# Other PSUM banks and another block order around a down projection, and ScalarE's copies moved ahead of its exponentials

### What does this kernel compute?

```python
def conv_ffn(h, w_up, dw_w, dw_b, w_down):           # FFN_DIM = 2816
    u = causal_dwconv(h @ w_up, dw_w) + dw_b
    a, v = jnp.split(u, 2, axis=-1)
    return (jax.nn.silu(a) * v) @ w_down             # the down stage

def even_mixer(h, ...):                              # layer 0
    ...
    oa = dense_gqa_attention(qa, ka, va) * jax.nn.silu(ga)
    ob = mla_attention(q_lat, q_rope, ckv, k_rope, w_uv) * jax.nn.silu(gb)
    return jnp.concatenate([oa, ob], axis=-1) @ w_out   # the units "eout"

def odd_mixer(h, ...):                               # layer 1
    qc, kc, vc, gc = jnp.split(h @ w_in, ...)        # the units "oq", "ok", "ov", "og"
    oc = windowed_sink_attention(qc, kc, vc, sink, slopes)
    return (oc * jax.nn.silu(gc)) @ w_out            # the units "oout"

for layer in range(2):
    shift, scale, gate = jnp.split(silu(c) @ ada_w[layer] + ada_b[layer], 3, axis=-1)
    h = rms_norm_2(x, norm_w[layer]) * (1 + scale) + shift
    x = x + gate * (even_mixer if layer == 0 else odd_mixer)(h, ...)
```

### What does the change do?

The down stage's units 0 and 1 first add to banks 2, 3 and 7, and then to 6, 4, 5, 1 and 0; the wait for the modulation sums goes from the head of the stage to the first block of bank 4. Of the last four units, the first three add to banks 0 and 1 before the fourth is waited for. The output units from the fourth on take banks from a pool of their own. In both attention loops ScalarE's copies stand ahead of the exponentials.

```diff
-EOUT_BANKS = (0, 1, 2)
+EOUT_BANKS, EOUT_REST = (0, 1, 2), (3, 0, 1, 2)
...
             LATE = FC - 4
-            pe.wait_ge(*dve_did.at(("ada", ADA_UP - 1)))
-            for i in range(FC):
-                u = UNIT[("down", i)]
-                pe.wait_ge(w_split.sem, u + 1)
+
+            def down_rows(i):
+                pe.wait_ge(w_split.sem, UNIT[("down", i)] + 1)
                 pe.wait_ge(*dve_did.at(("fa", i)))
-                for n in (2, 3, 6, 7, 4, 5, 1, 0) if i < LATE else ():
-                    if i == 0:
-                        bank.take(pe, (n,), ("down", n))
+
+            for part in (2, 3, 7), (6, 4, 5, 1, 0):
+                for i in range(2):
+                    down_rows(i)
+                    for n in part:
+                        if n == 4 and i == 0:
+                            pe.wait_ge(*dve_did.at(("ada", ADA_UP - 1)))
+                        if i == 0:
+                            bank.take(pe, (n,), ("down", n))
+                        m = down_block(i, n)
+                    if n == 0:
+                        m.then_inc(*unit_done.up(UNIT[("down", i)]))
+            for i in range(2, LATE):
+                down_rows(i)
+                for n in (2, 3, 7, 6, 4, 5, 1, 0):
                     m = down_block(i, n)
-                if i < LATE:
-                    m.then_inc(*unit_done.up(u))
+                m.then_inc(*unit_done.up(UNIT[("down", i)]))
...
+            for i in range(LATE, FC - 1):
+                down_rows(i)
+                for n in range(2):
+                    down_block(i, n)
+            down_rows(FC - 1)
             for n in range(DC):
-                for i in range(LATE, FC):
+                for i in range(LATE if n >= 2 else FC - 1, FC):
                     m = down_block(i, n)
...
             for i in range(len(eout), DC):
-                unit("eout", i, src=e_parts)
+                unit("eout", i, src=e_parts, pool=EOUT_REST)
...
+                if 2 <= i < n + 2:
+                    ab_copy(i - 2)
                 if i < n:
                     ab_exp(i)
-                if 2 <= i < n + 2:
-                    ab_copy(i - 2)
...
+                if 2 <= i < n + 2:
+                    c_copy(i - 2)
                 if i < n:
                     c_exp(i)
-                if 2 <= i < n + 2:
-                    c_copy(i - 2)
```

### What does the profiler show before the change?

How to read it: one execution, slowest core, us unless ns; L and a number is a source line. 1 busy time by engine, 2 the same in 40 slices (tenths; PEclk the granted TensorE clock), 3 DMA queues, 4 the chain that set the end, 5 groups by cost and what they waited for, 6 DMA issues and landing times. The chain is left out here.

```text
span 1365.3 us, 19690 instructions
## 1 busy us (share of the span) xinstructions
PE 1316.9 (96%) x7254; PEld 1036.5 (76%) x7254; DVE 820.5 (60%) x1586; ACT 440.2 (32%) x948; POOL 637.6 (47%) x523
## 2 busy tenths in 40 slices
PE   7999999999999999999999999999999999999996
PEld 5897766688888888888788788876556788767675
DVE  4898689914554777777572456535655254156643
ACT  4201455523122112222110332255656122244521
POOL 5865222246676666666576365532000365622230
PEclk9999999999999999999999989999999999999998
DMA  5622110112343455555543124211000123211111
GB/s 177 239 68 77 32 41 24 46 62 83 103 169 123 169 187 200 199 186 191 178 155 95 44 93 152 88 47 32 0 1 1 62 83 93 93 38 41 32 47 62
DMA packets 37522, 130.24 MB, mean 95 GB/s; under 512 B 4544, under 2 KB 4800, under 8 KB 37184
## 3 DMA queue, kind: packets, MB, share of 16 engines
q1 hardware_dynamic: 26640, 93.11, 21.3%
q10 hardware_dynamic: 10800, 35.98, 7.1%
HBM read 126.98 MB, written 2.10 MB: 95 GB/s over the span
## 5 line engine op out<-in xcount | busy, mean ns | idle before, releaser
L1044 POOL TENSOR_TENSOR wlo<-raw,whi 128x1024 fp32r<-128x1024 f32 x171 | 417.0, 2438 | 14.3
L1040 POOL TENSOR_TENSOR whi<-raw,ones 128x2 fp32r<-128x2 f32 x171 | 40.9, 239 | 677.5 <-DMA raw<-in_w 677.5
L461 PE MATMUL bank<-ysplit,whi 128*128 128x512 f32 x984 | 314.5, 398 | 2.1 <-DVE xbuf L2254 2.1
L461 PE MATMUL bank<-hhi,whi 128*128 128x512 f32 x536 | 218.1, 407 | 0.4 <-DVE arena L2164 0.4
L461 PEld LDWEIGHTS bank<-ysplit,whi 128*128 128x128 f32 x984 | 184.4, 190 | 38.9 <-issue 3.2
L461 PE MATMUL bank<-hhi,wlo 128*128 128x512 f32 x536 | 209.9, 392 | 0.0
L461 PE MATMUL bank<-hlo,whi 128*128 128x512 f32 x536 | 209.4, 391 | 0.0
L461 PE MATMUL bank<-ysplit,wlo 128*128 128x512 f32 x496 | 194.9, 393 | 0.0
L1041 POOL TENSOR_SCALAR whi<-raw 128x1022 fp32r<-128x1022 f32 x171 | 185.8, 1086 | 0.0
L461 PEld LDWEIGHTS bank<-hhi,whi 128*128 128x128 f32 x536 | 100.9, 188 | 25.6 <-issue 6.6
L461 PEld LDWEIGHTS bank<-hhi,wlo 128*128 128x128 f32 x536 | 100.9, 188 | 22.0
(11 more groups left out here) (315 smaller groups left out, 2100.5 us busy)
## 6 DMA issues: line engine op xcount, KB each, us to landing
raw<-in_w SPq DMA_DIRECT2D x171, 512.0 KB, 3.6
arena<-in_ada ACTq DMA_DIRECT2D x48, 512.0 KB, 4.3
xbuf<-in_xT ACTq DMA_DIRECT2D x12, 256.0 KB, 5.6
xbuf<-in_w ACTq DMA_DIRECT2D x1, 2048.0 KB, 8.9
first<-in_w ACTq DMA_DIRECT2D x1, 2048.0 KB, 8.4
out_t<-xbuf SPq DMA_DIRECT2D x8, 256.0 KB, 2.2
xbuf<-in_xT SPq DMA_DIRECT2D x4, 256.0 KB, 6.4
first<-in_uq ACTq DMA_DIRECT2D x1, 768.0 KB, 6.5
```

Source lines behind the costliest of these rows:

```text
L461: m = mm(b[:, :], w[:, s, k * P:(k + 1) * P], x, start=(k == 0 and part == 0), stop=(k == DC - 1 and part == 2))
L1040: g.tensor_tensor(whi[:, s, 0:2], raw[:, s, 0:2], ones[:, :], ALU.mult)
L1044: g.tensor_tensor(wlo[:, s, :], raw[:, s, :], whi[:, s, :].bitcast(F32), ALU.subtract)\
```

### How fast was the old version?

| | |
|---|---|
| time, median of 3 runs | 1367.89 us (1366.27 to 1368.05) |
| profiled execution, its own time | 1367.87 us |
| its span | 1365.3 us |
| TensorE busy | 1316.9 us (96%) |
| VectorE, ScalarE, GpSimd busy | 820.5, 440.2, 637.6 us |
| granted TensorE clock, mean | 0.987 |
| down stage, blocks start | 660.8 to 785.9 us |
| exponential of dense and latent attention (L1445) | 64 of 807 ns |

### What happened to the run time?

The kernel now needs 1.0% less time.

The changed kernel takes 1354.13 us (median of 6 runs, 1349.93 to 1357.43), beside 1367.97 us before. The ratio is 0.9896 with a 95% interval of 0.9875 to 0.9916: faster by 14.2 us (1368 x 0.0104; the medians differ by 13.8). One of the six executions of the kernel before took 2616.91 us; it counts in the median and not in the ratio, which compares fast runs alone. The prediction was 1356 us, in a range of 1351 to 1361.

What follows compares the result with a forecast made beforehand. TensorE was taken to bound the kernel, 1316.9 of 1365.3 us busy, so only its own waits could be won. Gains of 16.1 us less losses of 4.2 us gave 11.9 us, so 1356 us, range 1351 to 1361.

Steps and rivals of the forecast that it cites:

- Down stage, both ends: Down stage's start and end: stands of 3.3 and 2.3 us go with their clock loss; gains 4.4 and 3.6 us.
- A new wait of 0.3 us for bank 0: Down stage's start: six blocks of 0.7 us now run first; 0.3 us of new waiting for bank 0 was allowed.
- ScalarE's copies: Attention loop: transposes wait 5.5 us for copies behind two 0.8 us exponentials; with copies ahead, 4.5 us come back.
- The feared other side: Attention loops: later exponentials make each of 32 steps wait 0.8 us, 26 us lost, kernel 1382 us; chance of slower 0.03.
- Fourth output unit: Output units: its bank is free earlier, gaining 3.6 us with the clock; the next unit waits 0.8 us in bank 0.
- First windowed scores: Windowed attention's start: gate unit 0 moves to bank 2, which the first scores take; loss 3.4 us.
- The shift of the banks' turns: Behind the output units: the rotation of banks shifts, costing 0.8 us there and 3.4 us at the windowed attention.
- The clock term: Windowed attention's first scores: a likely clock drop, 1.4 us.
- The forecast's own three terms: Windowed attention's first scores: 2.6 us for bank 2, less a 0.7 us wait behind it, plus 1.4 us of clock.
- Rest of the windowed attention: Windowed attention behind its first scores: the prediction's sum has no term for it.

### Why was the prediction right, and which terms were off?

The time, 1354.13 us, lies 2 us from the forecast of 1356 us, and the main cause is the one forecast: TensorE, 96% busy, was standing at four places for things that it did not yet need or that another engine could have done sooner, and the change took these stands away together with half-clock stretches behind them. With the new down stage alone the kernel was 9.3 us faster, with ScalarE's copies moved ahead alone 7.8 us faster, and with the output units' new pool alone no faster (ratio 1.0014); together, with the 1.9 us that the pool costs by its ratio, that is 15.2 us, beside 14.2 us for the whole change. That the total came so near the forecast is in part luck, since its terms were off by up to 2.4 us in both directions.

Term by term, in the two traces:

- **Down stage, both ends: forecast 8.0 us, measured 8.9 us.** At its start TensorE stood 3.3 us for VectorE's modulation sums, which only banks 4 and 5 need; at its end 2.3 us for the last unit's weights. After the change it stands nowhere in the stage and its clock is 1.00 throughout. The Trainium skill, PSUM — Partial Sum Buffer, section "Engine vs sequencer instructions", says that matmuls start and complete in program order; the trace agrees, since one wait at the head of the stage had held up blocks for banks that were free. A new wait of 0.3 us for bank 0 had been allowed for and did not come: VectorE's last reading of it ended at 662.9 us, while its first block, the eleventh of 0.68 us from 656.7 us, was due at 663.5. The stage's blocks take 5.6 us less, of which 2.3 us are the stand at the end; the other 3.3 us are the two half-clock stretches, on average 1.65 us each, where 1.4 and 1.3 had been put down. The one at the stage's end lies in these two slices of the kernel before (clock 0.78 and 0.88):

```profile
760.00:765.00 5.00, 2.74 (x8) 1.92 (x7) 0.00 (x0) 0.00 (x0) 3.15 (x3) 0.78 0.35 105
765.00:770.00 5.00, 5.00 (x21) 4.03 (x21) 0.72 (x2) 1.86 (x3) 2.79 (x2) 0.88 0.00 0
```

- **ScalarE's copies: forecast 4.5 us, measured 6.9 us.** The mechanism was right, since the seven stands of 5.5 us in all went, but the term was too small in two ways. All of them went, where 1 us had been kept back. And a stand costs more than its listed idle time: in the kernel before, where the transposes stood 0.29 us they started 2.27 us after the scores ahead of them (1043.22 to 1045.49 us), and 1.82 us where they did not (1048.43 to 1050.25), because scores that are shown with 1.98 us otherwise overlap the transposes by 0.16 us. An estimate from this one pair is 0.16 us in each of seven places, 1.1 us, which leaves 0.3 us of the 6.9 open. With the down stage alone changed, six stands of 4.8 us are left, and this attention takes 5.8 us longer than in the changed kernel, as the same working gives. The feared other side, exponentials that come too late, did not happen: in both loops TensorE shows no new wait for an exponential.
- **Fourth output unit: forecast 3.6 us less 0.8 us, measured 2.8 us.** It moved to a bank that is free earlier, and its stand of 2.1 us went. The first odd query unit then follows the last output unit into bank 0 and stands 0.89 us. The profile names GpSimd's weight split as the releaser, but that unit's split is the one below, done at 1080.5 us (counted back from the last of 171 splits), while VectorE's addition out of bank 0 ended at 1089.5 and the matmul started at 1089.62:

```profile
1078.08 2.41 POOL L1059 TENSOR_TENSOR wlo<-raw,whi 128x1024 fp32r<-128x1024 f32 x1
...
1088.77 0.75 DVE L2269 SCALAR_TENSOR_TENSOR xbuf<-bank,modc,xbuf 128x512 f32<-128x512 f32 x1 [2.57 <-PE bank L461]
...
1089.62 0.47 PE L461 MATMUL bank<-ysplit,whi 128*128 128x512 f32 x1 [0.89 <-POOL wlo L1059]
```

- **First windowed scores: forecast a loss of 3.4 us, measured 5.1 us.** The shift of the banks' turns was foreseen: with five output units taken out of the default pool's count, gate unit 0 moved from bank 3 to bank 2, and the scores that need bank 2 stood 3.51 us for it; 0.73 us of that stand was there before, so 2.8 us are new, where 2.6 were forecast. The clock term was mis-sized: 1.4 us was forecast from stretches of 3.4 us at half clock, but here the matmuls were slow from 1174.5 to 1180.5 us. From the first scores to those of the third step it took 8.25 us without a wait, against 6.57 before, of which 0.70 were a wait: the slow matmuls cost 2.4 us. Not foreseen was that gate unit 0 itself waits 0.34 us in bank 2, for ScalarE's copy of the value unit that used it last. (The forecast's own three terms, 2.6 - 0.7 + 1.4, add up to 3.3.) With gate unit 0 put back into bank 3 and all else changed, the stand and the slow stretch went, and the kernel took 1348.26 us. So this side effect takes back about a quarter of what the rest of the change brings: 5.2 us by the two traces, and 5.9 of 20.1 us by the ratios, one of which rests on four runs.
- **Rest of the windowed attention: forecast nothing, 1.2 us lost.** A stand of 1.59 us for the last outputs was there before and is 1.53 us after, but this time the clock fell behind it (0.76 in 1280 to 1285 us). That differs between executions and is no effect of the new order: with the copies moved alone, this attention took 107.6 us from first to last scores, against 108.0 before, and with the down stage alone, which leaves it as it was, 109.6 us, and there the clock fell too.

The sum was off by only 2.3 us because these errors have both signs and in part cancel.

### What carries over to other kernels?

Put each wait at the first instruction that needs it: on an engine that works in order, a wait at the head of a stage delays also the blocks that were ready, and work on free buffers can run ahead of it. When buffers are handed out by turns, taking some users out of a pool shifts every later user; look up where each one lands, and whom its new buffer makes wait. Before moving a copy ahead of an exponential, check which of them has its input first, and whether the busiest engine waits for the buffer that the copy frees.

### What was not expected of the hardware?

The same stand can cost clock in one execution and none in another. A stand of 2.10 us ahead of the fourth output unit was followed by slices at 0.66 in the kernel before, and at 1.00 with the down stage alone changed and with the copies alone moved. The slice before the change is this:

```profile
1080.00:1085.00 5.00, 5.00 (x16) 3.93 (x15) 0.84 (x2) 0.86 (x2) 4.86 (x5) 0.66 0.39 153
```

A stand of 1.5 to 1.6 us at the end of the windowed attention left the clock at 1.00 in the kernel before and took it to 0.76 in the changed one. The stands of 3.3 and 2.2 to 2.3 us at the down stage's ends lowered it in all three profiled executions that have them. The Trainium skill, TensorE: Matmul & The Clock Gate, section "What's actually happening", calls the number of matmuls at the low clock variable from run to run of one kernel; it tells this of a kernel's start, and these traces show the like behind stands in its middle.

The clock also fell where no stand is listed. Behind the down stage, where the change touches nothing, TensorE does sums by matmuls of one column (128x1); in the kernel before it ran at half clock for 10.2 us from 793.5 us, though no wait is listed between 785 and 805 us, and with the output units' pool alone changed it stayed at full clock:

```profile
795.00:800.00 5.00, 5.00 (x22) 4.71 (x22) 1.39 (x8) 0.18 (x1) 4.92 (x6) 0.50 0.00 0
...
795.00:800.00 5.00, 4.82 (x32) 4.08 (x32) 1.55 (x9) 0.18 (x1) 4.90 (x4) 1.00 0.10 16
```

From the last block of the down stage to the first scores of dense attention that made 97.8 us against 93.5. What decides it is not shown. So in these runs the removal of a short stand gives back its idle time, and its clock only in part of the executions. The 24 runs of the kernel before alone spread over 10.2 us, from 1362.52 us at a mean granted clock of 0.990 to 1372.7 us at 0.983.
